# Weight chunks through two half-chunk buffers, and a third chunk per layer kept on chip, in a two-layer decoder trunk

## The edit

The weight buffers become two of half a chunk (8 KB in each partition), so that one half is multiplied while the next lands; the room goes to a third kept chunk per layer: chunk 1 in the first layer, chunk 4 in the second. The total room is the same. A chunk that goes through the buffers is loaded by two DMAs of 1 MB, each when a half buffer is free, and TensorE waits for each half. The first half is given free before the chunk is done, by an increment attached to its last matmul or by one after the first head's product was emptied. For row products (the tokens are stationary) a half is the first or last four of the eight contraction tiles, as the layout had it; for column products (the weights are stationary) the host now stores each chunk as its left 256 columns, then its right 256. Kept chunks too are loaded as two halves. The ring of ten, the chunks staged in it, and the table of slots stay as they are.

```diff
+HALF_KD = KD // 2
...
+HALF_CH = CH // 2
...
-KEPT = ((7, 9), (13, 15))
+KEPT = (((1, 0), (1, 1), (7, 0), (7, 1), (9, 0), (9, 1)), ((4, 0), (4, 1), (13, 0), (13, 1), (15, 0), (15, 1)))
 
 
 def homes():
 
-    streamed = 0
+    staged, halves = 0, 0
     for layer in range(DEPTH):
         for b in range(NBLK):
             for c in range(CHUNKS[layer]):
-                if c in KEPT[layer]:
-                    yield "kept", KEPT[layer].index(c)
-                    continue
-                n = streamed
-                streamed += 1
-                if n < NWB:
-                    yield "wbuf", n
-                elif n < NWB + len(STAGED_AT):
-                    yield "ring", n - NWB
-                else:
-                    yield "wbuf", n - len(STAGED_AT)
+                in_ring = (c, 0) not in KEPT[layer] and halves >= NWB and staged < len(STAGED_AT)
+                for part in range(2):
+                    if (c, part) in KEPT[layer]:
+                        yield "kept", KEPT[layer].index((c, part))
+                    elif in_ring:
+                        yield "ring", staged
+                    else:
+                        yield "wbuf", halves
+                        halves += 1
+                staged += in_ring
...
-        wbuf = sb("wbuf", NWB * CH).rearrange("p (n k c) -> p n k c", n=NWB, k=KD)
+        wbuf = sb("wbuf", NWB * HALF_CH).rearrange("p (n w) -> p n w", n=NWB)
         ring = sb("ring", RING * 2 * D).rearrange("p (r d) -> p r d", r=RING)
         staged = ring.rearrange("p (n r) d -> p n (r d)", r=2)
-        kept = sb("kept", len(KEPT[0]) * CH).rearrange("p (n k c) -> p n k c", n=len(KEPT[0]), k=KD)
+        kept = sb("kept", len(KEPT[0]) * HALF_CH).rearrange("p (n w) -> p n w", n=len(KEPT[0]))
...
+                        for part in range(2):
+                            kind, n = HOMES[2 * t + part]
+                            half = slice(part * HALF_CH, (part + 1) * HALF_CH)
+                            if t == part == 0:
+                                quarter, other = slice(0, CH // 4), slice(CH // 4, CH // 2)
+                                sp.dma_start(wbuf[:, 0, quarter], w[:, quarter]).then_inc(sem("quarter_chunk_in"), 16)
+                                sp.dma_start(wbuf[:, 0, other], w[:, other]).then_inc(sem("chunk_in0"), 16)
+                            elif kind == "ring":
+                                if part == 0:
+                                    if n >= STAGED:
+                                        sp.wait_ge(sem("staged_free"), n - STAGED + 1)
+                                    at = STAGED_AT[n]
+                                    sp.dma_start(staged[:, at], w).then_inc(sem(f"staged_in{at}"), 16)
+                            elif kind == "kept":
+                                if b == 0:
+                                    if layer:
+                                        sp.wait_ge(sem(f"kept_used{n}"), layer * NBLK)
+                                    sp.dma_start(kept[:, n], w[:, half]).then_inc(sem(f"kept_in{n}"), 16)
+                            else:
+                                if n >= NWB:
+                                    sp.wait_ge(sem("halves_free"), n - NWB + 1)
+                                sp.dma_start(wbuf[:, n % NWB], w[:, half]).then_inc(sem(f"chunk_in{n % NWB}"), 16)
...
-                        elif kind == "ring":
-                            if n >= STAGED:
-                                sp.wait_ge(sem("staged_free"), n - STAGED + 1)
-                            at = STAGED_AT[n]
-                            sp.dma_start(staged[:, at], w).then_inc(sem(f"staged_in{at}"), 16)
-                        elif kind == "kept":
-                            if b == 0:
-                                if layer:
-                                    sp.wait_ge(sem(f"kept_used{n}"), layer * NBLK)
-                                sp.dma_start(kept[:, n].rearrange("p k c -> p (k c)"), w).then_inc(sem(f"kept_in{n}"), 16)
-                        else:
-                            if n >= NWB:
-                                sp.wait_ge(sem("chunks_free"), n - NWB + 1)
-                            sp.dma_start(wbuf[:, n % NWB].rearrange("p k c -> p (k c)"), w
-                                         ).then_inc(sem(f"chunk_in{n % NWB}"), 16)
...
-            pool.wait_ge(sem("half_chunk_in"), 16)
+            pool.wait_ge(sem("chunk_in0"), 16)
             pool.dma_start(rowc, io["rows"].to_broadcast([P, 2 * HD + 3 * SH])).then_inc(sem("rows_loaded"), 16)
-            pool.wait_ge(sem("chunk_in1"), 16)
+            pool.wait_ge(sem("kept_in1"), 16)
...
             def next_chunk():
-                kind, n = HOMES[chunks[0]]
-                layer = int(chunks[0] >= NBLK * L0_CHUNKS)
+
                 chunks[0] += 1
-                if chunks[0] == 1:
+                return chunks[0] - 1
+
+            def half_in(t, part):
+
+                kind, n = HOMES[2 * t + part]
+                if t == part == 0:
                     pe.wait_ge(sem("quarter_chunk_in"), 16)
                     return wbuf[:, 0]
                 if kind == "kept":
-                    pe.wait_ge(sem(f"kept_in{n}"), 16 * (layer + 1))
+                    pe.wait_ge(sem(f"kept_in{n}"), 16 * (int(t >= NBLK * L0_CHUNKS) + 1))
                     return kept[:, n]
                 if kind == "ring":
                     at = STAGED_AT[n]
                     pe.wait_ge(sem(f"staged_in{at}"), 16 * (n // STAGED + 1))
-                    return staged[:, at].rearrange("p (k c) -> p k c", k=KD)
+                    return staged[:, at, part * HALF_CH:(part + 1) * HALF_CH]
                 pe.wait_ge(sem(f"chunk_in{n % NWB}"), 16 * (n // NWB + 1))
                 return wbuf[:, n % NWB]
 
+            def rows_in(t, part):
+
+                return half_in(t, part).rearrange("p (k c) -> p k c", c=CW)
+
+            def columns_in(t, part):
+
+                return half_in(t, part).rearrange("p (k c) -> p k c", k=KD)
+
+            def first_half_free(t):
+
+                kind, n = HOMES[2 * t]
+                return sem({"wbuf": "halves_free", "kept": f"kept_used{n}"}[kind])
+
+            def first_half_used(ins, t):
+
+                if HOMES[2 * t][0] != "ring":
+                    ins.then_inc(first_half_free(t), 1)
+
             def chunk_free():
 
-                kind, n = HOMES[chunks[0] - 1]
-                pe.sem_inc(sem({"ring": "staged_free", "wbuf": "chunks_free", "kept": f"kept_used{n}"}[kind]), 1)
+                kind, n = HOMES[2 * chunks[0] - 1]
+                pe.sem_inc(sem({"ring": "staged_free", "wbuf": "halves_free", "kept": f"kept_used{n}"}[kind]), 1)
 
             def chunk_used(kind):
 
                 pe.wait_ge(sem(kind + "_full"), jobs[kind])
                 chunk_free()
 
-            def row_products(out, lhsT, w, first=True, last=True, cols=CW, tick=None, between={}, tiles=range(KD)):
+            def row_products(out, lhsT, t, first=True, last=True, tick=None, between={}, tiles=range(KD)):
 
                 for k in tiles:
-                    ins = pe.matmul(out[:, 0:cols], lhsT[:, k], w[:, k], start=first and k == tiles[0],
+                    if k % HALF_KD == 0:
+                        w = rows_in(t, k // HALF_KD)
+                    ins = pe.matmul(out, lhsT[:, k], w[:, k % HALF_KD], start=first and k == tiles[0],
                                     stop=last and k == tiles[-1])
+                    if k == HALF_KD - 1:
+                        first_half_used(ins, t)
                     if tick is not None and k % 2 and k < tiles[-1]:
                         yield tick + k // 2 + 1
                     if k in between:
                         between[k]()
                 return ins
 
-            def column_products(out, w, tick, tiles=range(CW // P)):
+            def column_products(out, t, tick, tiles=range(CW // P)):
 
                 for n, j in enumerate(tiles):
                     if n:
                         yield tick + n
+                    if j % 2 == 0:
+                        w = columns_in(t, j // 2)
                     for k in range(KD):
-                        ins = pe.matmul(out[:, n * P:(n + 1) * P], w[:, k, j * P:(j + 1) * P], hnT[:, k],
+                        ins = pe.matmul(out[:, n * P:(n + 1) * P], w[:, k, j % 2 * P:(j % 2 + 1) * P], hnT[:, k],
                                         start=k == 0, stop=k == KD - 1)
+                    if j == 1 and len(tiles) > 2:
+                        first_half_used(ins, t)
                 return ins
...
-                                ins = pe.matmul(out_z, hnT[:, k], w[:, k], start=k == 0, stop=k == KD - 1)
+                                if k % HALF_KD == 0:
+                                    w_z = rows_in(w, k // HALF_KD)
+                                ins = pe.matmul(out_z, hnT[:, k], w_z[:, k % HALF_KD], start=k == 0, stop=k == KD - 1)
+                                if k == HALF_KD - 1:
```

(40 more changed lines are left out.)

## What the kernel has to compute

```python
for layer in range(2):                       # x: 256 tokens x 1024, float32
    hn = rmsnorm(h, attn_norm[layer])
    if layer % 2 == 0:  mix = pool_attention_mixer(hn, ...)   # projections 1024x2048 in, 1024x1024 out
    else:               mix = ssd_mixer(hn, ...)              # projections 1024x6176 in, 2048x1024 out
    h = h + mix
    h = h + peer_ffn(rmsnorm(h, ffn_norm[layer]), ...)

def peer_ffn(xb):                            # per block of 128 tokens
    q = xb @ w_q                             # 1024 x 2048
    idx, gate = top16 of 128 x 128 experts, for each of 8 heads   # 128 experts per token
    act = gelu(sum(expert_u[idx] * xb))      # gathered rows of 1024
    return sum((gate * act) * expert_v[idx]) # gathered rows of 1024
```

## Baseline

| | before |
|---|---|
| median of 3 runs | 1611.21 us (1610.96 to 1612.33) |
| the profiled execution | 1614.47 us, its span 1612.7 us |
| TensorE / VectorE / ScalarE / GpSimd busy | 75% / 70% / 40% / 38% |
| bytes moved by DMA | 660.88 MB, 410 GB/s over the span |
| share of 16 DMA engines: gathers / weights and other direct loads | 81.1% / 17.6% |
| granted TensorE clock, mean | 0.876 of full speed |

### Profiler output for the unedited kernel

The page is one execution under the profiler, slowest core; times in us unless marked ns, Lnnn a source line. Parts: engine busy times, 40 slices in busy tenths (PEclk is TensorE's granted clock), DMA queues, the critical chain, the costliest instruction groups (busy, mean ns, idle before and its releaser), DMA issues.

```text
span 1612.7 us, 22279 instructions
## 1 busy us (share of the span) xinstructions
PE 1205.9 (75%) x7488; PEld 595.8 (37%) x7488; DVE 1134.9 (70%) x3098; ACT 651.5 (40%) x1743; POOL 606.2 (38%) x542
## 2 busy tenths in 40 slices
PE   8977776778749886958887788799688865555556
PEld 3652232235416663422354366544235611111111
DVE  4497768568787587776677867779857876666654
ACT  0233245333336564652232466557323333333332
POOL 1034334433334244323433324532433344444442
PEclk9988897989979998988998789899898977877777
DMA  9889999999999999999999999999999999999996
GB/s 374 353 327 412 423 422 414 423 422 422 421 420 381 420 424 421 418 424 423 421 418 422 390 426 420 422 421 423 421 422 411 421 422 421 419 420 416 420 417 277
DMA packets 84082, 660.88 MB, mean 410 GB/s; under 512 B 9376, under 2 KB 9648, under 8 KB 11392
## 3 DMA queue, kind: packets, MB, share of 16 engines
q0 software_dynamic: 74752, 540.13, 81.1%
q1 hardware_dynamic: 9216, 119.34, 17.6%
HBM read 658.38 MB, written 1.05 MB: 409 GB/s over the span
## 4 chain that ended last, share of the span: by engine, by line
DMA 21%; PE 21%; DVE 11%; issue 4%; ACT 3%; POOL 1%; POOLq 0%; DVEq 0%; ACTq 0%
DMA ring<-in_experts,idx 21%; PE acc L958 9%; DVE ring L1636 4%; PE act_bank L632 4%; PE dve_bank L618 3%; PE act_bank L865 2%; DVE onehot L374 1%; POOL ring L522 1%; ACT diag L1186 1%; DVE scratch L374 1%; PE dve_bank L835 1%; PE dve_bank L845 1%; ACT coefs L1177 1%; DVE picked L374 1%; DVE pos_f L374 1%
## 5 line engine op out<-in xcount | busy, mean ns | idle before, releaser
L522 POOL DMA_INDIRECT ring<-in_experts,idx x510 | 579.5, 1136 | 931.3 <-PE acc L958 738.2
L1636 DVE CUSTOM_DVE_ANT_0 ring<-ring,hn 128x1024 f32<-128x1024 f32 x512 | 621.6, 1223 | 332.8 <-DMA ring<-in_experts,idx 311.8
L958 PE MATMUL acc<-ring,diag 64*64 64x512 f32 x4080 | 606.2, 719 | 294.8 <-ACT diag L1186 269.2
L958 PEld LDWEIGHTS acc<-ring,diag 64*64 64x64 f32 x4080 | 153.6, 152 | 649.2 <-ACT diag L1186 396.8
L1017 ACT ACTIVATE acts<-dots 128x2 f32<-128x2 f32 x256 | 52.1, 204 | 752.6 <-DVE dots L1636 748.2
L632 PE MATMUL act_bank<-hnT,wbuf 128*128 128x128 f32 x1664 | 215.2, 289 | 28.2 <-ACT h L1097 20.9
L632 PEld LDWEIGHTS act_bank<-hnT,wbuf 128*128 128x128 f32 x1664 | 203.3, 202 | 68.6 <-issue 58.7
L1017 ACT ACT_TABLE_LOAD x148 | 189.9, 1283 | 12.6 <-DVEq L378 2.2
L1186 ACT ACTIVATE diag<-cst,coefs 128x64 f32<-128x64 f32 x512 | 150.2, 340 | 8.5 <-PE acc L958 0.2
L1177 ACT ACTIVATE coefs<-acts,gate 128x1 f32<-128x1 f32 x512 | 122.8, 286 | 11.9 <-ACT scratch L1017 0.4
L1017 ACT ACTIVATE scratch<-act_bank 128x512 f32<-128x512 f32 (+3 forms) x73 | 35.7, 489 | 89.6 <-PE act_bank L632 58.4
(11 more groups left out here) (167 smaller groups left out, 1009.0 us busy)
## 6 DMA issues: line engine op xcount, KB each, us to landing
wbuf<-in_weights SPq DMA_DIRECT2D x45, 2048.0 KB
ring<-in_weights SPq DMA_DIRECT2D x6, 2048.0 KB, 18.8
kept<-in_weights SPq DMA_DIRECT2D x4, 2048.0 KB, 26.1
ring<-in_experts,idx POOLq DMA_INDIRECT x510
wbuf<-in_weights SPq DMA_DIRECT2D x2, 512.0 KB, 6.4
wbuf<-in_weights SPq DMA_DIRECT2D x1, 1024.0 KB
scratch<-in_bias POOLq DMA_DIRECT2D x1, 1024.0 KB, 12.1
scratch<-in_bands POOLq DMA_DIRECT2D x1, 768.0 KB, 13.5
```

The costliest lines, as they stand in the source:

```text
L522: pool.indirect_dma_start(ring[:, n % RING], None, io[f"experts{layer}"], bass.IndirectOffsetOnAxis(idx[:, at:at + 1], 0),).then_inc(sem(f ...
L958: last[rows] = pe.matmul(acc[rows][half][home:home + HALF_P], diag[part, n % DIAGS], ring[part, slot, D + half * CW:D + (half + 1) * CW], ...
L1636: dve.tensor_tensor_reduce(out=ring[:, slot, 0:D], in0=ring[:, slot, 0:D], in1=hn[:, phase % NBLK], scale=1.0, scalar=0.0, op0=ALU.mult, o ...
```

## A guess before measuring

DMA bandwidth at 422 GB/s was taken as the bound from the first gathers on. From 1611.2 us, 5.0 us saved in the second layer, 0 in the first, and 1.3 us lost to waits gave 1607.5 us, range 1603 to 1615.

## Measured

New time over old: 1.0022, so close to no change.

| | before | change |
|---|---|---|
| median, 8 runs each | 1612.30 us (1610.72 to 1613.81) | 1616.03 us (1613.45 to 1619.72) |
| ratio to before | | 1.0022, 95% interval 1.0013 to 1.0031 |
| a second set of 11 runs, beside 15 of before | 1612.26 us | 1617.09 us (1613.94 to 1620.21), ratio 1.0030, interval 1.0021 to 1.0039 |
| bytes moved by DMA | 660.88 MB | 656.70 MB |
| the profiled execution | 1614.47 us | 1613.79 us |

The change is slower by 3.7 us in the first set and 4.8 us in the second. Its runs spread over 6 us where those of before spread over 3, and the profiled run is one of its fastest, while that of before is slower than all of its eight runs. The two profiles are therefore compared stretch by stretch, not by their spans.

The account below looks back on a forecast made before the run.

Parts of the forecast that it names:

- DMA bandwidth bounds the kernel, so the time is bytes over rate: From the first gathers on, over 340 us of the middle: sixteen engines always busy at 422 GB/s, TensorE a fifth idle.
- The first layer's saved load: First layer's second block: two chunks already loaded ahead before the gathers, bytes after 80 us unchanged; saves about nothing.
- The second layer's saved load: Last phase with side work, DMA share 1.01: dropping 2.1 MB at 422 GB/s saves 5.0 us.
- Short waits for half chunks: TensorE waits for halves taking an estimated 5 us to land; queued gathers mostly keep DMA busy; 1.3 us of loss.
- The danger lies in the output projection: Output projection: TensorE busy 29.55 of 30 us, slack only behind it, so waits for halves are not free there.
- The way to end slower: TensorE-bound stretches: some sixteen halves each a good microsecond late, ring dry, about 13 us lost, 1619 us; slower given 0.16.

## Afterwards

### Why the prediction was wrong

It forecast a gain of 3.7 us, 1607.5 us in a range of 1603 to 1615; the change lost 3.7 us and took 1616.03 us (ratio 1.0022, interval 1.0013 to 1.0031; 1.0030 when measured again). **The main cause is that the half-sized buffers cost more than the 5 us that the kept chunks save: about 4 us because weights now travel in rows of 8 KB instead of 16 KB, and about 5 us (4 to 6) because one half buffer of look-ahead is too little; TensorE waits for late halves, most of all in the second layer's first projections.** The first cost is measured by itself; the second is a difference between kernels.

- *DMA bandwidth bounds the kernel, so the time is bytes over rate.* Right as to the bound: the DMA share is 1.01 over the middle (520 to 860 us) in both kernels. But the sum took the rate of 422 GB/s as fixed, and that step failed. The change lowers the rate to 417 GB/s. One part is the row size. With nothing changed but each whole-chunk load of the kernel before split in two, both issued at once, the kernel took 1616.24 us against 1612.40 us (ratio 1.0025, interval 1.0016 to 1.0035), the rate over the middle was 420 GB/s, and the weights' queue took 17.9% of the span instead of 17.6% for the same bytes. This term, about 4 us, was missing from the prediction.
- *The first layer's saved load is worth nothing, since it was loaded ahead in idle time.* Right. Before the first gather the DMA engines now fall idle at 70 us instead of 75 us. The bytes moved from 80 us to the end fell by only 2.1 MB of the 4.2.
- *The second layer's saved load is worth 5.0 us.* The price is right for a stretch without late halves: four profiles with 2.1 MB less between 80 and 490 us reached the landing of the 144th of the 512 gathers 4.9 us earlier than three without. Beside late halves it seems to be less. When the change's third kept chunk in the second layer was loaded again after all, the kernel took 1617.49 us, 0.4 to 1.5 us over the change. When that chunk was not kept, it took 1619.49 us, 2.4 us over. The bytes saved there lie beside a stretch in which the DMA engines of the change are short of work (399 GB/s from 1000 to 1040 us; 420 and 421 GB/s in these two). So by the medians 0.4 to 2.4 us of the 5.0 is left there. That it is less than 5.0 is clear only for the reload (ratio 1.0031, at most 1.0043, where 5.0 us would have given 1.0054 or more); for the other the difference of 2.4 us is uncertain by some 2 us.
- *Short waits for half chunks cost 1.3 us.* The mechanism was right, but the size and the place were wrong. The estimate took 5 us for a half to land, which is the transfer alone. In the trace a half issued at 513.94 us, when its buffer came free, has its first packet at 517.4 us and its last at 522.3 us, and TensorE goes on at 523.13 us: 9.2 us from the freeing of the buffer. TensorE had 6.6 us of work left.

The row of TensorE at that wait, from the timeline of the change (start, duration, lines; in brackets the idle time before it and what ended it):

```profile
517.50 2.05 PE L662 MATMUL act_bank<-hnT,wbuf 128*128 128x128 f32 x16
519.86 0.63 PE L672 MATMUL act_bank<-cst,h 128*128 128x128 f32 x4 [0.30 <-PE act_bank L662]
523.13 1.09 PE L662 MATMUL act_bank<-hnT,wbuf 128*128 128x128 f32 x6 [2.65 <-DMA wbuf<-in_weights]
```

TensorE stands for 2.65 us with no work. The sums of the gathered rows are issued behind it on the same engine, so the ring's slots are freed late as well. A few such waits in a row (3.5, 2.7 and 3.2 us at the start of the first block's projections, 2.7, 3.4 and 2.5 us at that of the second's) would use up the gathers that the ring holds in stock. Some 50 us after the last of these three in the second block the DMA engines run short, in a stretch where TensorE is busy nearly all the time, as two windows of 5 us show:

```profile
1015.00:1020.00 5.00, 4.85 (x44) 4.07 (x44) 1.88 (x4) 2.54 (x5) 3.59 (x3) 1.00 0.85 306
1020.00:1025.00 5.00, 5.00 (x48) 4.16 (x40) 3.66 (x11) 3.50 (x12) 2.80 (x3) 1.00 0.98 354
```

The kernel before moves 424 GB/s in both of these windows:

```profile
1015.00:1020.00 5.00, 4.95 (x44) 3.80 (x36) 2.47 (x4) 1.88 (x3) 2.63 (x3) 1.00 1.02 424
1020.00:1025.00 5.00, 4.90 (x43) 3.62 (x44) 2.71 (x8) 3.76 (x10) 2.58 (x3) 1.00 1.02 424
```

That the waits lead to the hole is an inference from their order in time. They are not enough by themselves: the two kernels that load the chunk again for the second block have waits of the same length in the same place, and move 420 and 421 GB/s from 1000 to 1040 us. What is shown is that one more half of look-ahead removes both: with three half buffers and five kept halves per layer TensorE never waited for weights, the stretch from 1000 to 1040 us moved 420 GB/s, and the kernel took 1614.54 us, 1.5 to 2.5 us less than the change although it loads more. With four half buffers and two kept chunks it took 1616.06 us, about the same as the change, with 5.0 us more bytes to move. With the saved bytes priced at 5.0 us, both put the late halves at 4 to 6 us. The traces give the same size without that price. From the landing of the 144th gather to that of the 388th each of these kernels moves the same 332.2 MB; the change took 799.7 and 802.0 us in its two profiles, the kernel before 792.7 us. Of these 7.0 to 9.3 us the smaller rows explain an estimated 3.2 us (4,608 packets of 16 KB, each now two of 8 KB, which took 11.2 ns more in the kernel with the split loads, over 16 engines), and 3.8 to 6.1 us are left. The waits themselves add up to 25 us; most of that does not show in the time.

- *The danger lies in the output projection, where TensorE is busy 29.55 of 30 us.* Wrong. No wait for weights occurred there. All twelve were at the column products, the products whose weights are stationary.
- *The way to end slower was late halves, the ring running dry behind them.* That is half of what happened; at 4 to 6 us it would by itself have left the time about the same. It took the price of the smaller rows as well to make it slower.

Together: 5.0 us saved, 4 us for the rows, 4 to 6 us for the look-ahead, which is 3 to 5 us slower; measured 3.7 and 4.8. As a sum of medians this is no test, since the look-ahead's 4 to 6 us were found as what is left over; the stretch of equal bytes is the check from another side. That the second layer's saved bytes brought so little is counted as no further term but as a part of the look-ahead's loss; that is a reading and was not tested.

Still open: how the 4 to 6 us divide between the first and the second block, and why a kernel with four half buffers, where TensorE never waited for weights, had a thin stretch of its own at 640 to 680 us (395 GB/s; TensorE was busy 38.53 of the 40 us).

### What to carry to other kernels

Where DMA bandwidth is the bound, price a change of buffers in two currencies: the bytes that it saves in the saturated part, and what the remaining bytes then cost each. A smaller buffer makes shorter rows. A difference of 1.8% in the packets' time (627.4 ns against 616.2 ns for 16 KB), on 92 MB of weights, costs 3.9 us, nearly the 5.0 us that 2.1 MB fewer were worth. Size look-ahead by the time from freeing a buffer to its data being usable, not by the transfer alone; here 9 us against 5 us.

A load saved in time in which the DMA engines are idle is worth nothing. The change itself may make such time: loading one saved chunk again cost 0.4 to 1.5 us here, not 5.0.

### What the hardware showed that was not expected

**Before a load's first packet pass about 3.5 us.** Whole chunks issued at 507.24, 519.52 and 533.37 us in the kernel before had their first packets at 510.8, 523.1 and 536.8 us; the median of its 44 loads after 95 us is 3.45 us. Halves of the change issued at 496.38, 513.94 and 530.64 us had theirs at 499.8, 517.4 and 534.1 us. With two whole buffers TensorE never waited for weights; with half-sized ones this time is over a third of the refill of 9.2 us. From the last packet to TensorE's going on it was 0.9 us.

**The size of its rows goes with a queue's share.** From a weight load's first packet to its last, the weights' packets of 16 KB moved on average 63% of the bytes and the gathers' packets of 8 KB the rest: a chunk landed in a median of 8.0 us. With 8 KB on both sides the share was 47%, and the same chunk, as two halves, took 11.0 us. That fits the one wait for weights, of 2.2 us, in the kernel with nothing but split loads. The Trainium skill (DMA: Bandwidth & Descriptors, Queues, rings and completion order) says that each engine "round-robins between the queue rows it has work for, at *packet* granularity", a packet there being a group of typically 9 to 17 descriptors. The shares of 63% and 47% are near the two thirds and the half that turns of equally many rows on both sides would give; how many rows make a turn, they do not show.

**A thin stretch shows less in the DMA share than in the rate.** In the change's window from 1020 to 1025 us the DMA share is 0.98 and the rate 354 GB/s, because packets took longer: the gathers' packets of 8 KB took 359 ns on average, against 316 ns in the kernel before, and 436 ns against 314 ns in the window ahead of it. Over 640 to 680 us the share is 1.00 at 399 GB/s, where the kernel before has 1.01 at 417 GB/s.
